# A hybrid attention layer: the order of x loads, V transposes and projection units in the opening

## What was changed

The x loads from tile 2 on are issued when the load two tiles back has landed, no longer when a TensorE unit has ended; the weights of the second pass follow the landing of tile 6. For tiles 0 and 1 a new unit VN makes `V1` on TensorE: 16 matmuls of V4's rows with shifted windows of a 0/1 matrix `vsel`, and one copy on ScalarE. Tiles 2 and 3 keep the way through DRAM, but SyncE issues the load back at a later place in its list (at RQ of tile 3 and of tile 4), and waits for no V store at Q. RQ, K and V of tile 2 move ahead of the first step, and the units of tiles 3 and 4 are put one or two steps sooner.

```diff
+    c["vsel"] = (np.arange(516)[None, :] == 4 * k + 4).astype(np.float32)
...
-    lead = tile(0) + tile(1)
+    lead = tile(0) + [("VN", 0, 0, 0)] + tile(1) + [("VN", 0, 1, 0)] + tile(2)[:3]
...
-    spread(tile(2), 0, 3)
-    spread(tile(3), 3, 7)
-    spread(tile(4), 7, 11)
+    spread(tile(2)[3:], 0, 1)
+    spread(tile(3), 1, 5)
+    spread(tile(4), 5, 10)
...
+    FIRSTV = [(2, ("RQ", 0, 3, 0)), (3, ("RQ", 0, 4, 0))]
...
+    def pe_natural_v(e, u, seen):
+
+        T = u[2]
+        if "vsel" not in seen:
+            seen.add("vsel")
+            e.wait_ge(m_vsel.sem, 16)
+        e.wait_ge(m_ea.sem, m_ea.at[("V", 0, T, 0)])
+        bank = pe_bank(e, u)
+        for b in range(4):
+            for r in range(4):
+                mm = e.matmul(bank[:, b * 128:(b + 1) * 128], lhsT=vsel[:, 128 * b + 4 - r:128 * b + 132 - r], rhs=V4[:, 4 * T + r, :],
+                              start=(r == 0), stop=(r == 3))
+        mm.then_inc(m_un.sem, 1)
...
-                e.wait_ge(m_v0[st["T"]].sem, 16)
+                if st["T"] < 2:
+                    e.wait_ge(m_ea.sem, m_ea.at[("VN", 0, st["T"], 0)])
+                else:
+                    e.wait_ge(m_v0[st["T"] - 2].sem, 16)
...
+        elif kind == "VN":
+            e.copy(out=V1[:, 4 * T:4 * T + 4, :].rearrange("p b c -> p (b c)"), in_=bank[:, :]).then_inc(m_ea.sem, 1)
...
         for t in range(8):
-            if t == 2:
-                e.wait_ge(m_un.sem, m_un.at[("V", 0, 0, 0)])
-            elif t == 3:
-                e.wait_ge(m_un.sem, m_un.at[("Q", 0, 1, 0)])
-            elif t >= 4:
-                e.wait_ge(m_un.sem, m_un.at[("RQ", 0, t - 2, 0)])
+            if t >= 2:
+                e.wait_ge(m_xT[t - 2].sem, 16)
             e.dma_start(out=xT[:, t], in_=d_xT[t].rearrange("p (k f) -> p k f", k=8)).then_inc(m_xT[t].sem, 16)
...
+                e.dma_start(out=vsel, in_=dc["vsel"][:, :]).then_inc(m_vsel.sem, 16)
...
-        e.wait_ge(m_un.sem, m_un.at[("RQ", 0, 5, 0)])
+        e.wait_ge(m_xT[6].sem, 16)
         e.dma_start(out=wA[1], in_=d_wA[1].rearrange("p (k f) -> p k f", k=8)).then_inc(m_wA[1].sem, 16)
...
-            e.wait_ge(m_vst.sem, m_vst.at[(0, 0, T)])
-            e.dma_start(out=V1[:, 4 * T:4 * T + 4, :], in_=t_v[tsl, :].rearrange("(b p) c -> p b c", p=128)).then_inc(m_v0[T].sem, 16)
-            if T == 3:
-                e.dma_start(out=V16[:, 0:16, :].rearrange("p s c -> p (s c)"), in_=t_v[0:2048, :].rearrange("(m s) c -> m (s c)", s=16)).then_inc(m_v16.sem, 16)
...
+        for T0, at in FIRSTV:
+            if u == at:
+                e.wait_ge(m_vs0[T0 % 2].sem, m_vs0[T0 % 2].at[T0])
+                e.dma_start(out=V1[:, 4 * T0:4 * T0 + 4, :], in_=t_v[T0 * 512:(T0 + 1) * 512, :].rearrange("(b p) c -> p b c", p=128)).then_inc(m_v0[T0 - 2].sem, 16)
+                if T0 == 3:
+                    e.wait_ge(m_vs0[0].sem, m_vs0[0].at[2])
+                    e.dma_start(out=V16[:, 0:16, :].rearrange("p s c -> p (s c)"), in_=t_v[0:2048, :].rearrange("(m s) c -> m (s c)", s=16)).then_inc(m_v16.sem, 16)
```

More of the change, by code:

```diff
@@ L321, in build @@
     mixT = [place(4096 * i, [128, 4, 512], BF16) for i in range(2)]
+    vsel = place(0, [128, 516], BF16)
     mst = [place(8192 + 1024 * i, [128, 512], BF16) for i in range(3)]
@@ L436, in build @@
     m_eye = tally("identity_in", 16)
+    m_vsel = tally("v_order_in", 16)
     m_kt = [tally("k_cos_sin_in%d" % i, 16) for i in range(2)]
@@ L467, in build @@
     m_rows0 = [tally("first_rows_in%d" % t, 64) for t in range(4)]
-    m_v0 = [tally("first_v1_in%d" % t, 16) for t in range(4)]
+    m_v0 = [tally("first_v1_in%d" % t, 16) for t in (2, 3)]
     m_vst = tally("v_rows_out", 16)
+    m_vs0 = [tally("first_v_rows_out%d" % i, 16) for i in range(2)]
     m_v1 = tally("v1_in", 16)
@@ L534, in build @@
     vbuf = {u: n % 2 for n, u in enumerate(VLONG)}
-    ACTU = ("Q", "K", "KT", "V", "BQ", "BK", "BKT", "BV", "G", "BG", "SH", "SHR", "SHB")
+    ACTU = ("Q", "K", "KT", "V", "VN", "BQ", "BK", "BKT", "BV", "G", "BG", "SH", "SHR", "SHB")
     def transposed(u):
@@ L575, in count_unit @@
         if kind == "V" and j == 0 and T < 4:
-            m_vst.add((0, 0, T))
+            m_vs0[T % 2].add(T)
             if T == 3:
@@ L821, in pe_unit @@
             pe_transpose(e, u, seen)
+            return
+        if kind == "VN":
+            pe_natural_v(e, u, seen)
             return
@@ L1621, in sp_unit @@
             e.wait_ge(m_ea.sem, m_ea.at[u])
+            if T >= 2:
+                e.wait_ge(m_vs0[T % 2].sem, m_vs0[T % 2].at[T - 2])
             e.dma_start(out=t_v[T * 512:(T + 1) * 512, :].rearrange("(n r) c -> n (r c)", r=4),
-                        in_=V4[:, 4 * T:4 * T + 4, :].rearrange("p r c -> p (r c)")).then_inc(m_vst.sem, 16)
+                        in_=V4[:, 4 * T:4 * T + 4, :].rearrange("p r c -> p (r c)")).then_inc(m_vs0[T % 2].sem, 16)
         elif kind == "V" and T % 4 == 3:
```

## The program it belongs to

```python
def _project(x, pos, w_in):
    h = jnp.einsum('bsd,de->bse', x, w_in)          # x (8, 4096, 1024), w_in (1024, 3328)
    qa, ka, va, ga, qb, kb, vb, gb = jnp.split(h, SPLIT_IDX, axis=-1)
    qa = _rope(qa.reshape(b, s, A_HEADS, HEAD_DIM), pos)      # rotary on 16 of 64 features
    ka = _rope(ka.reshape(b, s, A_HEADS, HEAD_DIM), pos)
    ...

def _prompt_layer(x, w_in, sinks, w_o, ln_g, ln_b):
    qa, ka, va, ga, qb, kb, vb, gb = _project(x, pos, w_in)
    parts = []
    for _, d in ((128, 1), (512, 4), (2048, 16)):             # mixer A, 8 heads: three dilations
        m, den, o = _band_partial(_dilate(qa[:, :, :, None], d), _dilate(ka, d), _dilate(va, d))
        parts.append((_undilate(m, b, s, d), _undilate(den, b, s, d), _undilate(o, b, s, d)))
    oa = _merge(parts)
    ...                                                       # mixer B, 8 query / 2 KV heads, one band
    y = _output(x, oa, ob, ga, gb, w_o, ln_g, ln_b)           # silu gates, output projection, LayerNorm
```

## Where the time went without the edit

| what | value |
|---|---|
| time before, median of 3 runs | 1029.62 us (1024.57 to 1041.24) |
| the profiled execution's own time | 1027.44 us |
| its span, slowest core (core 2) | 1025.9 us (cores: 1004.0 to 1025.9) |
| TensorE matmul busy | 828.4 us, 81% |
| VectorE / ScalarE busy | 626.2 us (61%) / 608.8 us (59%) |
| GpSimd busy | 50.9 us, 5% |
| mean granted TensorE clock, core 2 | 0.915 |
| DMA | 131.25 MB, mean 128 GB/s |
| x loads (`xT_sb<-xT`) | 8 of 1024 KB, 12.7 us each to landing (median) |

### Its profile

One profiled execution on the slowest core, in us unless ns is written; L12 is line 12 of the kernel. 1 busy time (PEld: TensorE's weight loads), 2 busy tenths in 40 slices (PEclk: granted clock), 3 DMA queues, 4 the chain that ended last, 5 costly groups with the idle time before them and its releaser, 6 DMA issues.

```text
span 1025.9 us, 25086 instructions; the slowest of 8 cores (1004.0 to 1025.9 us)
## 1 busy us (share of the span) xinstructions
PE 828.4 (81%) x8788; PEld 480.5 (47%) x8788; DVE 626.2 (61%) x1282; ACT 608.8 (59%) x989; POOL 50.9 (5%) x78
## 2 busy tenths in 40 slices
PE   2759669869989888788797988799998878888865
PEld 1545435635646546465374534354443434434322
DVE  0315236665775766667756545367665878776786
ACT  1436237756567665477667757567665546565662
POOL 1000000101010110000000000000000000000000
PEclk9979889998999899899899789899999989899888
DMA  9858842576694786765443418227342655542443
GB/s 156 153 131 189 156 108 63 76 163 125 165 147 86 127 154 143 161 119 103 85 125 95 101 51 211 92 63 192 112 140 93 166 161 130 149 133 80 144 141 129
DMA packets 139510, 131.25 MB, mean 128 GB/s; under 512 B 63244, under 2 KB 119836, under 8 KB 137468
## 3 DMA queue, kind: packets, MB, share of 16 engines
q1 hardware_dynamic: 108764, 104.78, 36.7%
q0 software_dynamic: 30624, 24.88, 18.2%
HBM read 115.74 MB, written 37.83 MB: 150 GB/s over the span
## 4 chain that ended last, share of the span: by engine, by line
PE 48%; DMA 15%; DVE 11%; issue 11%; ACT 9%; SPq 4%; DVEq 0%; ACTq 0%; POOL 0%; POOLq 0%
PE ps_u L855 16%; PE ps_u L867 11%; PE ps_u L862 7%; PE scores L891 5%; PE ps_o L929 4%; DMA pkva<-arena 4%; DMA arena<-ca 3%; PE ps_d L945 3%; DMA t_v<-arena 3%; ACT arena L1078 2%; DMA arena<-wA 2%; DMA arena<-arena 2%; DVE arena L1469 1%; DVE arena L1383 1%; SPq L1588 1%
## 5 line engine op out<-in xcount | busy, mean ns | idle before, releaser
L855 PE MATMUL ps_u<-xT_sb,arena 128*128 128x512 bf16 x1024 | 262.2, 405 | 51.0 <-DMA xT_sb<-xT 21.4
L1078 ACT ACTIVATE arena<-scores 128x1024 bf16<-128x1024 f32 (+1 forms) x236 | 238.2, 1015 | 57.8 <-PE scores L891 56.2
L1383 DVE TENSOR_TENSOR arena<-arena 128x1024 bf16<-128x1024 bf16 (+1 forms) x236 | 160.3, 683 | 104.8 <-ACT arena L1078 103.2
L855 PEld LDWEIGHTS ps_u<-xT_sb,arena 128*128 128x128 bf16 x1024 | 97.5, 102 | 175.3 <-issue 87.0
L867 PE MATMUL ps_u<-arena,xT_sb 128*128 128x128 bf16 x2560 | 166.0, 226 | 13.1 <-ACT arena L1023 4.0
L867 PEld LDWEIGHTS ps_u<-arena,xT_sb 128*128 128x128 bf16 x2560 | 153.4, 101 | 25.7 <-issue 23.2
L862 PE MATMUL ps_u<-arena 128*128 128x512 bf16 x512 | 124.6, 393 | 25.5 <-DVE arena L1441 9.9
L929 PE MATMUL ps_o<-arena 128*64 128x128 bf16 (+1 forms) x1616 | 103.9, 247 | 48.1 <-DVE arena L1399 19.4
L891 PE MATMUL scores<-arena 64*128 64x128 bf16 (+1 forms) x1616 | 112.5, 257 | 20.2 <-DMA arena<-t_rotb 12.9
L929 PEld LDWEIGHTS ps_o<-arena 128*64 128x64 bf16 x1616 | 56.9, 115 | 118.5 <-issue 113.9
L1067 ACT COPY arena<-ps_u 128x512 f32<-128x512 f32 x64 | 37.6, 588 | 125.7 <-PE ps_u L855 120.3
(11 more groups left out here) (146 smaller groups left out, 839.6 us busy)
## 6 DMA issues: line engine op xcount, KB each, us to landing
arena<-ca SPq DMA_DIRECT2D x48, 256.0 KB, 5.4
arena<-x SPq DMA_DIRECT2D x21, 512.0 KB, 5.1
y<-arena SPq DMA_DIRECT2D x21, 512.0 KB, 3.0
arena<-c_CS SPq DMA_DIRECT2D x16, 512.0 KB, 5.1
xT_sb<-xT POOLq DMA_DIRECT2D x8, 1024.0 KB, 12.7
pkva<-arena SPq DMA_DIRECT2D x32, 256.0 KB, 4.0
arena<-t_v SPq DMA_DIRECT2D x15, 512.0 KB, 5.6
arena<-ca POOLq DMA_DIRECT2D x48, 128.0 KB, 5.9
```

What stands on the lines that cost most here:

```text
L855: mm = e.matmul(bank[:, :], lhsT=w[:, kc, c:c + 128], rhs=rhs, start=(kc == 0), stop=(kc == 7))
L1078: e.activation(out=pT[i % 3][:, :, lo:], in_=scores[i % 2][:, :, lo:], func=AF.Exp, scale=0.125).then_inc(m_ex.sem, 1)
L1383: e.tensor_tensor(out=p, in0=p, in1=m, op=ALU.mult).then_inc(m_mk.sem, 1)
```

## On the chip

Change in run time: +1.7%.

The changed kernel took 1046.28 us (median of 4 runs, 1042.18 to 1051.62) against 1027.09 us for the kernel before: ratio 1.0170, 95% interval 1.0106 to 1.0233. It is slower beyond the noise; whether by more than 2% is open. The profiled execution took 1042.18 us, with a span of 1040.6 us on its slowest core. The forecast was 1012 us, range 1001 to 1026.

The account below looks back on a forecast made before the run. The prediction took TensorE's waits for transfers in the opening as what the change acts on: 10 + 9 - 2.6 = 16.4 us off 1027 to 1030 us, about 1012 us, range 1001 to 1026.

Parts of the forecast that it names:

- Tile 1's rotary rows of Q come sooner: Opening: SyncE, no longer standing at the V store, reaches these rows some 5 us sooner; TensorE meanwhile does tile 2's units.
- the first term of the sum: 10 us counted as regained of TensorE's 14.1 us idle while waiting for tile 0's V, then tile 1's rotary rows.
- The first stretch: Opening stretch of 18 us with TensorE busy 3.89, waiting for tile 0's V, then tile 1's rotary rows; 10 us regained.
- The way to the other side: Early x loads crowd small transfers on DMA engines, each landing 5 to 10 us later: 1034 us; over 2% slower, chance 0.04.
- second and third stretch: Opening stretches of 17 and 22 us, hanging on K and V row stores; 9 of 16.7 us of TensorE idleness regained.
- TensorE makes V's order itself: Opening: the 11.7 us wait for tile 0's V through DRAM goes; 32 added matmuls cost 2.6 us, plus two copies.
- What is gained in the opening passes through to the end: After the opening the order of work is the same, so the whole 16.4 us gain was to reach the final time.

## Afterwards

### Why the prediction was wrong

The main cause of the loss: with each x load issued when the load two tiles back lands, GpSimd's queue always holds one or two 1024 KB transfers in packets of 8 KB until the stream ends at about 85 us, and the transfers that SyncE issues beside them between 40 and 65 us take 31.7 to 37.0 us (medians by kind) in place of 5.8 to 15.2. Two of them hold the fourth attention step. On the slowest core TensorE stands for 26.2 us before its scores, for tile 1's rotary rows; ScalarE stands for 26.6 us before its exp, at a copy that waits for a 16 KB store of tile 1's Q. From 63 to 85 us no compute engine works. With the x loads (and the second pass's weights behind them) alone put back to the old pacing the changed kernel took 1028.0 us in place of 1046.3 (ratio to the kernel before 1.0022). With that pacing alone in the kernel before, it took 1048.9 us (ratio 1.0221). That it is how the loads are cut into packets, and not the bytes in flight, is shown by the same loads issued in quarters, with packets of 2 KB: 1030.4 us (ratio 0.9981). Size of the packets and number of transfers changed together there; a packet held its engine for 0.19 us in place of 0.68.

- *Tile 1's rotary rows of Q come sooner, since SyncE reaches them some 5 us earlier; they may land no faster.* SyncE did reach them sooner, at 42.6 us in place of 47.0. The step that failed is the time of the transfer, the first term of the sum. It was taken from before, 9.72 us, with a remark that it might not shrink. It became about 40 us: TensorE waited for the rows until 85.5 us. The first stretch was counted as 10 us gained; at the fourth attention step it was 25.0 us lost (median of the 8 cores). The Q store, the other transfer that holds this step, stood in no term of the sum: with the 512 KB cos/sin table of tile 3 moved from ahead of the rows to behind them, the rows landed 8.3 us sooner, the store at the same 85.0 us, and the kernel still took 1045.4 us.
- *The way to the other side: small transfers land 5 to 10 us later and the stall moves, 1034 us.* The mechanism was named rightly, its size was some three times too small, and it was given little weight. The profile before had the warning. With one or two x loads in flight from 45 to about 60 us the DMA share between 45 and 63 us was already 0.83 and a transfer of four times 8 KB took 9.72 us. But GpSimd issued no x load between 47 and 73 us, and from 55 to 65 us its queue took only 27.5% of the engines' time: that gap emptied SyncE's queue. The change filled it (85.7%).
- *With x in early, the K and V stores are quick and 9 us come back in the second and third stretch.* Right in direction and roughly in size: the first V store took 5.6 us in place of 23.56, and between step 12 and step 20 the changed kernel caught up from 22.2 to 12.2 us behind. The wait for the one K buffer stayed (9.9 us in place of 8.5), as said.
- *TensorE makes V's order itself: 11.7 us of waiting go, 2.6 us of matmuls come.* That wait did go. With the x loads paced as before, the remaining parts of the change put the kernel 7.3 us ahead at step 20 (142.2 in place of 149.5 us), where the prediction counted on 16.4 for the whole.
- *What is gained in the opening passes through to the end.* It failed in the kernel with the x loads put back: 8.3 us ahead at step 36 (191.1 in place of 199.4), 4.9 at step 40 (207.9 in place of 212.8), and no measurable difference in the time. TensorE's wait for a sample-token unit behind VectorE, which comes soon after step 40, does not account for the rest: it grew on five cores and fell on three, 4.0 to 4.3 us in the mean. Where the gain goes is open. A delay, on the other hand, did pass through: the changed kernel was 12.2 us late at step 20, and its slowest core ended 14.7 us late in the profiled executions (1040.6 in place of 1025.9 us).

The new order of the units was not what cost: it delays the first step by 8.1 us with the old x loads (50.7 in place of 42.6 us), and the fourth still starts 1.8 us sooner than before, which fits units that now fill waits.

The Trainium skill, "DMA: Bandwidth & Descriptors", section "Queues, rings and completion order", says that each DMA engine goes round its queue rows packet by packet, finishing a whole packet of one before it turns to the next. The runs agree in kind: with x packets of 0.19 us in place of 0.68, SyncE's queue moved 613 packets in 10 us in place of 315, beside 607 and 203 of GpSimd's.

What stays open: how long one small transfer takes among the others. With the cos/sin table moved behind the rows, the two 16 KB Q stores, issued about 0.6 us apart, landed at 57.7 and 85.0 us (medians of the 8 cores). A transfer has landed only when its last engine has, so unequal progress of the 16 engines would explain it; the profile does not name the engine of a packet, and it was not tried. Nor was a kernel in which ScalarE's copy of tile 2's Q does not wait for the store of tile 1's: the two use different buffers, and one semaphore counts the stores of both.

### What to carry to other kernels

A load that is in nobody's way by its bytes can be in the way by its packets: before bulk loads are made to follow one another without gaps, look for small transfers on another queue that an engine waits for, and read how long they take while a bulk load runs and how much of that time the gaps gave them. Issue such bulk loads in smaller packets, or hold them back where a small transfer is on the path; holding back one of them only moves the stall to the next small transfer (tile 2's V took 32.1 us). When an edit brings one transfer in sooner and the time stays, look at what else the same step waits for, on every engine that takes part in it. And price a transfer at the DMA load that it will meet, not at the one in the old trace.

### What the runs showed of the hardware

- A 16 KB store was 39.77 us under way while one or two 1024 KB loads with packets of 8 KB were always in flight on another queue, and both queues together kept the DMA engines 0.99 to 1.00 busy. With packets of 2 KB, at about the same rate (196 in place of 180 GB/s between 55 and 65 us), such stores took 8.5 us (median of four between 30 and 60 us) in place of 22.5 us.
- TensorE's granted clock was 0.50, its lower level of 1.2 GHz, in the 22 us in which it stood still; the next 8 matmuls of 128x512 took 3.57 us in place of the 1.83 us that the same unit took later. So a stall costs a little more than its length.
